# Projection block order, output projection's opening, and the expert loop's weight queue in a streaming encoder layer

## The chip, the cores and the metric

The kernel runs on one core of one Trainium2 chip. The metric is the device time of one execution in microseconds (us); the time before is 1338.39 us, the median of 3 runs (1334.17 to 1347.03). The engines are TensorE (PE; PEld is its weight load), VectorE (DVE), ScalarE (ACT), GpSimd (POOL) and SyncE (SP), which here issues transfers. An engine's own program is strictly in order, and engines wait for one another and for transfers on semaphores.

## The reference

One layer for two streams, a prompt (16 learned tokens and 1024 more) and 32 new samples with a cache of 2048 positions; width 1024, all in float32.

```
xn = rms_norm(h); sb_q, sb_k, sb_v, df_q, df_k, df_v = split(xn @ w_in)   # six blocks of 512 columns
df_q, df_k = partial_rope(df_q), partial_rope(df_k)        # k and v rows are outputs as well
o_sb = stick_breaking(sb_q, sb_k, sb_v)                    # 8 heads of 64
o_df = rms_norm((softmax(1) - lam * softmax(2)) @ df_v)    # 4 heads of 128, lam from four vectors
h = h + concat(o_sb, o_df) @ w_out
xn = rms_norm(h)
expert = best of 4 groups, then the top 2 of its 8 experts  # 32 experts in all
h = h + sum over the two: gate * (silu(xn @ w_gate) * (xn @ w_up)) @ w_down
y = rms_norm(h)
```

## The kernel before

The 1072 rows are nine row tiles: eight of 128, and one of 48 (32 samples and the last 16 prompt rows). float32 products are done as three products of rounded parts, hi*hi, lo*hi and hi*lo: ACT makes the hi part (a copy that rounds), DVE the lo part (the difference), of activations and weights alike. The program is a row of stages, each a block with five engine programs; at a stage's end all engines wait for each other, so the slowest engine, or a transfer that a stage waits for, sets the start of the next.

`project` (0 to about 352 us) multiplies by `w_in` in twelve blocks of 256 columns, in the order of the table `KINDS`, two blocks for each kind. For a block, `products(u)` on PE does one row tile after another; ACT copies the result to `nat`; for df q and df k DVE applies the rotary embedding; for q and k PE transposes the tile (`transpose_qk`) and DVE keeps it (`keep_qT`). The rows of k and v are stored by POOL. PE transposes unit u-1 after the products of unit u. `w_dram[:, ..., BW * b:BW * b + BW]` (L295) ties the weight columns to the block's number. After the loop DVE computes lambda (L519 to L527).

`attend` (359.5 on) is the prompt's attention; `stacked` (to 722.7) that of the samples and the tail rows, whose results go to the DRAM tensor `mix_scratch` in ten stores on SP, all behind a wait for the last of six results (`o_kept`, L1156 to L1163).

`mix_out` (722.7 to 871.1) is the output projection, residual, norm and router. For each row tile t: ACT and POOL compute the norm of the differential half (`sub`), DVE applies it to `mixt`; PE transposes this half (`transpose`), ACT and DVE make its hi and lo parts (`keep_T`; the stick-breaking half is already transposed in `mixT_sb` and needs only the parts); then `outputs(t, n)` multiplies by column half n of `w_out`, 24 matmuls for 8 row chunks of the weights. `split_w(i)` makes hi and lo parts of a quarter of `w_out`. The right half of `w_out` is loaded here, as one 2 MB transfer.

`route` (871.1 to 907.5) sorts rows into 33 tiles of up to 128 rows of one expert each. `experts` (907.5 to 1282.1) then runs over the tiles. SP loads `w_gate`, `w_up` and `w_down` of a tile's expert, 1 MB each, into rings of buffers; before each it waits for the transfer issued last but one, so that two are outstanding. POOL gathers the tile's rows (`next_gather`: a copy of the 128 indices to `token_idx`, then an indirect DMA into `xg`) and scatters the result `y` to `expert_rows` (`scatter`); both copies of indices are followed by a semaphore wait. In the loop POOL issues gather t, then scatter t-3. PE transposes `xg` (`psXe`), multiplies by gate and up weights (`psG`), and by the down weights (`psYe`). ACT's order in an iteration t is written out: parts of gate weights, sigmoid, parts of x, parts of up weights, `keep_y(t - 2)`, `split_down(t - 1)`, `keep_hT(t - 1)`. `keep_y(t - 2)` copies the result out of PSUM and waits for the scatter of the tile before to have landed, since there is one `y`. `combine` (to the end) adds both experts' rows, the residual and the last norm.

Of the kernel before, what the change touches and what calls it, by code (L numbers as in the profile page):

```python
# [184 lines left out]
def project(nc, A, g, st, sb, sem):  # L185
# [7 lines left out]
    KINDS = [("sb", "q"), ("sb", "k"), ("sb", "v"), ("df", "q"), ("df", "k"), ("df", "v")]  # L193
# [83 lines left out]
    def _(sp):  # L277
# [12 lines left out]
        def load_w(b, half):  # L290
            i = 2 * b + half
            before = [j for j in range(i) if w_slot(j) == w_slot(i)]
            if before:
                sp.wait_ge(w_lo_ready, before[-1] + 1)
            sp.dma_start(w[w_slot(i)], w_dram[:, chunks(half), BW * b:BW * b + BW]).then_inc(w_in[i % 4], 16)  # L295
# [123 lines left out]
    def _(dve):  # L419
# [77 lines left out]
        for u, (b, t) in enumerate(units):  # L497
# [11 lines left out]
            if u == first_unit[2]:  # L509
# [5 lines left out]
                red.then_inc(lam_sum, 1)  # L515

# [14 lines left out]
    def _(pe):  # L531
# [47 lines left out]
        for u, (b, t) in enumerate(units):  # L579
# [454 lines left out]
def stacked(nc, A, g, st, sb, sem):  # L1034
# [88 lines left out]
    def _(sp):  # L1123
# [32 lines left out]
        sp.wait_ge(o_kept, NJ)  # L1156
        sp.dma_start(g["mixd"][top:top + NS, 0:512], mix8[0:NS, 0:512]).then_inc(mix_stored, 16)
        sp.dma_start(g["mixd"][top:NTOK, 512:D], mix8[:, 512:D]).then_inc(mix_stored, 16)
        for p in range(HP):
            for half in range(2):  # L1160
# [3 lines left out]
                    .then_inc(mix_stored, 16)  # L1164
        sp.wait_ge(mix_stored, 160)
# [287 lines left out]
def load_expert(sp, nc, A, g, e):  # L1453
# [4 lines left out]
    if e >= 1:  # L1458
        sp.wait_ge(g["up_in"], 16 * e)
    sp.dma_start(gu[:, e % GRING, 0], A["w_gate"][0, e].rearrange("(p c) f -> p c f", c=KC)).then_inc(g["gate_in"], 16)  # L1460
    if e >= 1:
        sp.wait_ge(g["down_in"], 16 * e)
    sp.dma_start(gu[:, e % GRING, 1], A["w_up"][0, e].rearrange("(p c) f -> p c f", c=KC)).then_inc(g["up_in"], 16)
    sp.wait_ge(g["gate_in"], 16 * (e + 1))
# [4 lines left out]
def mix_out(nc, A, g, st, sb, sem):  # L1469
# [33 lines left out]
    r_full, r_kept = sem(st, "r_full"), sem(st, "r_kept")  # L1503
# [24 lines left out]
    def _(sp):  # L1528
# [7 lines left out]
        def load_x(t):  # L1536
# [11 lines left out]
        sp.dma_start(w[1][:, :, :], A["w_out"][0].rearrange("(c p) n -> p c n", p=P)[:, :, 512:D]) \  # L1548
            .then_inc(g["w_out_in"], 16)
# [52 lines left out]
    def _(act):  # L1602
# [8 lines left out]
        def split_w(i):  # L1611

            n, c = i // 2, slice(4 * (i % 2), 4 * (i % 2) + 4)
            act.wait_ge(g["w_out_in"], 16 * (n + 1))
            nc.scalar.activation(wh[n][:, c, :], w[n][:, c, :], ACT.Copy).then_inc(w_hi_ready, 1)

        def keep_T(use):
# [3 lines left out]
            if use[0] == "m" and use[1] < FULL:  # L1621
                t = use[1]
                nc.scalar.activation(mh[t % 2][:, 0:4, :], g["mixT_sb"][:, :, P * t:P * t + P], ACT.Copy)
# [17 lines left out]

        split_w(0)
        split_w(1)
        sub(0)
        keep_T(("m", 0))
        split_w(2)
        sub(1)
        split_w(3)
# [13 lines left out]
    def _(dve):  # L1662
# [22 lines left out]
        def keep_T(use):  # L1685
            u = use_of[use]
            m = rows_of(use[1])
            if use[0] == "m":
                dve.wait_ge(T_act, u + 1)
                for n in range(2):  # L1690
# [41 lines left out]
        then(nc.vector.memset(g["logits"][:, :, :], 0.0))  # L1732
        split_w(0)
        split_w(1)
        dve.wait_ge(gsub_in, 16)
        then(nc.vector.tensor_scalar(gsub[:, :], gsub[:, :], 1.0 - LAM_INIT, None, ALU.mult))
        sub(0)
        keep_T(("m", 0))
        split_w(2)
        sub(1)  # L1740
        split_w(3)
# [16 lines left out]
    def _(pe):  # L1758
# [17 lines left out]
        def outputs(t, n):  # L1776
            m = rows_of(t)
            u = use_of[("m", t)]
            if n == 0:
# [4 lines left out]
            for c in range(KC):  # L1784
# [6 lines left out]
            if n == 1:  # L1791
# [15 lines left out]

        transpose(("m", 0))
        for t in range(NT + 1):
            if 0 < t < NT - 1:  # L1810
                transpose(("m", t + 1))
            if t < NT:
                outputs(t, 0)
            if t == 0:
                transpose(("m", 1))
            if t >= 1:
                transpose(("x", t - 1))
            if t < NT:
                outputs(t, 1)
            if t >= 1:  # L1820
                router(t - 1)
# [13 lines left out]
def route(nc, A, g, st, sb, sem):  # L1835
# [43 lines left out]
    g_sub, g_exp, d_sub, d_exp = (sem(st, n) for n in ("g_sub", "g_exp", "d_sub", "d_exp"))  # L1879
# [17 lines left out]
    def _(dve):  # L1897
# [22 lines left out]
        V.tensor_tensor(ge[:, :, :], GL, gm[:, :, 0:1].to_broadcast([P, NT, NG]), ALU.subtract).then_inc(g_sub, 1)  # L1920
# [13 lines left out]
        V.tensor_tensor(dd[:, :], em[:, :, 1], em[:, :, 0], ALU.subtract).then_inc(d_sub, 1)  # L1934
# [530 lines left out]
```

## Time and profile before

| | |
|---|---|
| median of 3 runs | 1338.39 us |
| the profiled execution | 1336.64 us, its span 1334.8 us, mean granted PE clock 0.929 |
| PE busy | 1126.8 us, 84% of the span |
| DVE, ACT, POOL busy | 721.1, 588.4, 320.1 us |
| moved by DMA | 204.64 MB, 168.46 of it by the queue of SP, 35.09 by POOL's |

The page divides the span by engine. The shares are means over stages: in the projection PE is nearly always busy and the DMA engines mostly idle, in the expert loop both are near 0.9. So what an edit is worth must be read in its own stage. A row of the timeline gives the start, the duration, the engine, the line, what is written and read, and in brackets how long the engine had been idle and what released it; a releaser named PEq or POOLq is a sequencer at a stage's start. Windows give the busy time of every engine in a stretch, and the mean share of the sixteen DMA engines.

### The profile page before, as it was taken

The page shows a single profiled execution, that of the slowest core. Times are in us where ns is not written, and L with a number is a line of the kernel's source. Part 1 is how long each engine was busy: PE and PEld are TensorE (multiplying, and loading weights), DVE is VectorE, ACT ScalarE, POOL GpSimd, SP SyncE. Part 2 cuts the span into 40 slices and gives each one's busy share as a digit, 9 for nine tenths or more (in the row PEclk, how much of TensorE's full clock was granted, in tenths as well). Part 3 has the DMA queues.
Part 4 walks back from the last instruction along what each step waited for, and adds up shares of the span by engine and source line. Part 5 has one row for each costly group of instructions (what it writes and reads, how often), then busy time and mean ns, then how long its engine had stood idle before and what let it go on. Part 6 is the DMA issues. An engine that isn't in the chain of part 4 may idle for free. (4 is left out here: it accounts for less than half of the span.)

```text
span 1334.8 us, 22637 instructions
## 1 busy us (share of the span) xinstructions
PE 1126.8 (84%) x8231; PEld 910.4 (68%) x8231; DVE 721.1 (54%) x1296; ACT 588.4 (44%) x1090; POOL 320.1 (24%) x438
## 2 busy tenths in 40 slices
PE   5999999999679999997884999837999989888810
PEld 4999999999546666665564788635767767666600
DVE  4432114431156777774552554385778767766636
ACT  4421221121135676764542322105777766666512
POOL 1101210112122334673000211102222222222224
PEclk9999999999879999998987899957999999999955
DMA  5312221121230000002854431076999989988455
GB/s 182 117 35 71 75 87 43 56 73 59 83 132 9 9 10 10 17 10 70 299 157 152 131 113 44 32 289 239 340 334 330 337 315 326 324 317 314 178 198 212
DMA packets 76158, 204.64 MB, mean 153 GB/s; under 512 B 13657, under 2 KB 34393, under 8 KB 67632
## 3 DMA queue, kind: packets, MB, share of 16 engines
q1 hardware_dynamic: 60416, 168.46, 36.2%
q0 software_dynamic: 15664, 35.09, 7.3%
q8 instruction: 55, 0.90, 0.3%
q14 instruction: 23, 0.19, 0.0%
HBM read 183.97 MB, written 37.09 MB: 166 GB/s over the span
## 5 line engine op out<-in xcount | busy, mean ns | idle before, releaser
L559 PE MATMUL psP<-w_hi,xn_hi 128*128 128x256 f32 (+1 forms) x864 | 248.4, 288 | 3.5 <-DVE xn_lo L444 2.0
L559 PE MATMUL psP<-w_lo,xn_hi 128*128 128x256 f32 (+1 forms) x864 | 243.0, 281 | 0.0
L559 PE MATMUL psP<-w_hi,xn_lo 128*128 128x256 f32 (+1 forms) x864 | 242.1, 280 | 0.0
L559 PEld LDWEIGHTS psP<-w_hi,xn_hi 128*128 128x128 f32 (+1 forms) x864 | 156.6, 181 | 4.6 <-DVE xn_lo L444 2.4
L559 PEld LDWEIGHTS psP<-w_lo,xn_hi 128*128 128x128 f32 (+1 forms) x864 | 156.8, 182 | 0.0
L559 PEld LDWEIGHTS psP<-w_hi,xn_lo 128*128 128x128 f32 (+1 forms) x864 | 156.6, 181 | 0.0
L2298 DVE TENSOR_TENSOR gu_lo<-w_gu,gu_hi 128x768 fp32r<-128x768 f32 x132 | 120.2, 952 | 60.3 <-ACT gu_hi L2221 60.3
L2221 ACT ACTIVATE gu_hi<-w_gu 128x768 fp32r (+1 forms) x132 | 104.3, 844 | 96.2 <-DMA w_gu<-in_w_up 56.3
L355 ACT ACTIVATE nat<-psP 128x256 f32<-128x256 f32 (+1 forms) x104 | 40.0, 385 | 233.9 <-PE psP L559 233.9
L2286 DVE TENSOR_TENSOR down_lo<-w_dn,down_hi 128x1024 fp32r<-128x1024 f32 x66 | 77.9, 1222 | 37.8 <-ACT down_hi L2229 36.0
L973 DVE TENSOR_TENSOR_SCAN E<-E,edge 128x257 f32<-128x257 f32 (+7 forms) x32 | 82.0, 2562 | 20.5 <-POOL E L715 20.5
L2172 PE MATMUL psG<-gu_hi,xg_hi 128*128 128x512 f32 x198 | 81.3, 411 | 0.0
L720 POOL TENSOR_TENSOR rZ<-Z,minus_one 128x2 f32<-128x2 f32 x32 | 54.0, 1688 | 109.8 <-ACT Cb L931 109.8
L2172 PE MATMUL psG<-gu_hi,xg_lo 128*128 128x512 f32 x198 | 77.9, 393 | 0.0
L2172 PE MATMUL psG<-gu_lo,xg_hi 128*128 128x512 f32 x198 | 77.3, 390 | 0.0
L2163 PE MATMUL psG<-w_gu,xgT 128*128 (+1 forms) x132 | 65.2, 617 | 12.7 <-DVE hid L2281 9.6
L803 PE MATMUL psZd<-kT_df,qT_df 64*128 64x352 f32 (+9 forms) x224 | 52.4, 548 | 21.2 <-DVE Cb L994 11.4
L2229 ACT ACTIVATE down_hi<-w_dn 128x1024 fp32r (+1 forms) x66 | 66.2, 1060 | 0.0
L1789 PE MATMUL psYm<-wo_hi,mT_hi 128*128 128x512 f32 (+1 forms) x144 | 59.0, 410 | 2.7 <-issue 2.7
L2187 PE MATMUL psYe<-down_hi,hT_hi 128*128 128x512 f32 x132 | 55.1, 417 | 5.5 <-DVE hT_lo L2291 4.9
L1789 PE MATMUL psYm<-wo_lo,mT_hi 128*128 128x512 f32 (+1 forms) x144 | 57.3, 398 | 0.0
L1789 PE MATMUL psYm<-wo_hi,mT_lo 128*128 128x512 f32 (+1 forms) x144 | 57.3, 398 | 0.0
(319 smaller groups left out, 2350.4 us busy)
## 6 DMA issues: line engine op xcount, KB each, us to landing
w_gu<-in_w_gate SPq DMA_DIRECT2D x33, 1024.0 KB
w_gu<-in_w_up SPq DMA_DIRECT2D x33, 1024.0 KB, 7.4
w_dn<-in_w_down SPq DMA_DIRECT2D x33, 1024.0 KB, 7.5
w<-in_w_in SPq DMA_DIRECT2D x18, 512.0 KB, 3.5
y<-expert_rows SPq DMA_DIRECT2D x16, 512.0 KB, 6.4
Kc<-in_cache_sb_k SPq DMA_DIRECT2D x4, 1024.0 KB, 6.5
Vc<-in_cache_sb_v SPq DMA_DIRECT2D x8, 512.0 KB, 7.9
Kc<-in_cache_diff_k SPq DMA_DIRECT2D x4, 1024.0 KB, 9.3
```

The costliest lines, as they stand in the source:

```text
L559: last = nc.tensor.matmul(psP[0:m, u % NPS, 0:BW], x[:, c, tok], y[b % 2][:, c, :], start=first, stop=final)
L720: nc.gpsimd.tensor_tensor(rZ[:, 2 * j:2 * j + 2], Z[:, 2 * j:2 * j + 2], minus[:, :], ALU.pow) \
L803: last = nc.tensor.matmul(psZd[:, h, 0:b - a], g["qT_df"][d, r, m0:m0 + P], g["kT_df"][d, r, a:b], start=True, stop=(b <= m0))
L973: nc.vector.tensor_tensor_scan(u[:, ::-1], u[:, ::-1], edge[:, EDGE - n:EDGE + n + 1], 1.0, ALU.mult, ALU.max).then_inc(scanned, 1)
L1789: last = nc.tensor.matmul(psY[0:m, t % 2, 512 * n:512 * n + 512], x[t % 2][:, c, 0:m], y[n][:, c, :], start=first, stop=final)
L2163: nc.tensor.matmul(out, xgT[:, c, :], gu5[:, ds(slot, 1), :, c, :], start=(c == 0), stop=False)
L2172: last = nc.tensor.matmul(psG[:, :].rearrange("p (g f) -> p g f", g=2), x[:, k, :], w[:, half, :, c, :], start=False, stop=final)
L2187: last = nc.tensor.matmul(psY[:, n, :], x[:, c, :], w[:, c, 512 * n:512 * n + 512], start=first, stop=final)
L2221: nc.scalar.activation(gh[:, half:half + 1, x], gu5[:, ds(slot, 1), x, c:c + HALF, :], ACT.Copy).then_inc(gh_ready, 1)
L2229: nc.scalar.activation(dh[:, c:c + 1, :], dn4[:, ds(slot, 1), c, :], ACT.Copy).then_inc(dh_ready, 1)
L2286: nc.vector.tensor_tensor(dl[:, c:c + 1, :], dn4[:, ds(slot, 1), c, :], dh[:, c:c + 1, :].bitcast(F32), ALU.subtract).then_inc(dl_ready, 1)
L2298: nc.vector.tensor_tensor(gl[:, half:half + 1, x], gu5[:, ds(slot, 1), x, c:c + HALF, :], gh[:, half:half + 1, x].bitcast(F32), ALU.subtra ...
```

## The change

It has six parts.

1. `KINDS` now runs sb q, sb k, sb v, df k, df v, df q; the columns of `w_in` are looked up in `COLUMNS`, the old order. After the loop, PE transposes the last unit and DVE keeps it, since the last block is now a q block.
2. In `stacked` nine of the ten stores wait for two results only, and one store of 32 x 1024 waits for all six.
3. In `mix_out` the right half of `w_out` is loaded as two transfers. The hi and lo parts of the first tile's stick-breaking half are made first. The first two tiles' products are issued in halves of four weight chunks, tile 0's first half ahead of its transposes. ACT and DVE split the weights in another order: `split_w(3)` goes ahead of `sub(1)`, `sub(0)` ahead of `split_w(1)`.
4. In `route` two pairs of semaphores become one pair.
5. In the weight loads of `load_expert` and of the loop each transfer waits for the transfer of its own kind one tile before, so that three are outstanding.
6. In the loop `next_gather` copies the indices ahead of its wait for `xT_full`; ACT does `split_down(t - 1)` ahead of `keep_y(t - 2)`.

```diff
@@ -190,7 +190,8 @@
-    KINDS = [("sb", "q"), ("sb", "k"), ("sb", "v"), ("df", "q"), ("df", "k"), ("df", "v")]
+    COLUMNS = [("sb", "q"), ("sb", "k"), ("sb", "v"), ("df", "q"), ("df", "k"), ("df", "v")]
+    KINDS = [("sb", "q"), ("sb", "k"), ("sb", "v"), ("df", "k"), ("df", "v"), ("df", "q")]
     BW = 256
@@ -292,7 +293,8 @@
                 sp.wait_ge(w_lo_ready, before[-1] + 1)
-            sp.dma_start(w[w_slot(i)], w_dram[:, chunks(half), BW * b:BW * b + BW]).then_inc(w_in[i % 4], 16)
+            col = 512 * COLUMNS.index(kind_of(b)) + BW * (b % 2)
+            sp.dma_start(w[w_slot(i)], w_dram[:, chunks(half), col:col + BW]).then_inc(w_in[i % 4], 16)
@@ -513,6 +515,7 @@
                 red.then_inc(lam_sum, 1)
+        keep_qT(len(units) - 1)
@@ -582,6 +585,7 @@
                 transpose_qk(u - 1)
+        transpose_qk(len(units) - 1)
@@ -1153,15 +1157,16 @@
         top = FULL * P
-        sp.wait_ge(o_kept, NJ)
-        sp.dma_start(g["mixd"][top:top + NS, 0:512], mix8[0:NS, 0:512]).then_inc(mix_stored, 16)
-        sp.dma_start(g["mixd"][top:NTOK, 512:D], mix8[:, 512:D]).then_inc(mix_stored, 16)
+        sp.wait_ge(o_kept, 2)
+        sp.dma_start(g["mixd"][top + NS:NTOK, 512:D], mix8[NS:LAST, 512:D]).then_inc(mix_stored, 16)
         for p in range(HP):
                     .then_inc(mix_stored, 16)
+        sp.wait_ge(o_kept, NJ)
+        sp.dma_start(g["mixd"][top:top + NS, :], mix8[0:NS, :]).then_inc(mix_stored, 16)
         sp.wait_ge(mix_stored, 160)
@@ -1456,12 +1461,13 @@
     if e >= 1:
-        sp.wait_ge(g["up_in"], 16 * e)
+        sp.wait_ge(g["gate_in"], 16 * e)
     sp.dma_start(gu[:, e % GRING, 0], A["w_gate"][0, e].rearrange("(p c) f -> p c f", c=KC)).then_inc(g["gate_in"], 16)
     if e >= 1:
+        sp.wait_ge(g["up_in"], 16 * e)
+    sp.dma_start(gu[:, e % GRING, 1], A["w_up"][0, e].rearrange("(p c) f -> p c f", c=KC)).then_inc(g["up_in"], 16)
+    if e >= 1:
         sp.wait_ge(g["down_in"], 16 * e)
-    sp.dma_start(gu[:, e % GRING, 1], A["w_up"][0, e].rearrange("(p c) f -> p c f", c=KC)).then_inc(g["up_in"], 16)
-    sp.wait_ge(g["gate_in"], 16 * (e + 1))
     sp.dma_start(dn[:, e % DRING], A["w_down"][0, e].rearrange("(c p) n -> p c n", p=P)).then_inc(g["down_in"], 16)
...
@@ -1545,8 +1552,9 @@
         sp.dma_start(gsub[:, :], A["subln_g"].broadcast_to([P, DFV])).then_inc(gsub_in, 16)
-        sp.dma_start(w[1][:, :, :], A["w_out"][0].rearrange("(c p) n -> p c n", p=P)[:, :, 512:D]) \
-            .then_inc(g["w_out_in"], 16)
+        for c, done in ((slice(0, 4), w_right_in), (slice(4, 8), g["w_out_in"])):
+            sp.dma_start(w[1][:, c, :], A["w_out"][0].rearrange("(c p) n -> p c n", p=P)[:, c, 512:D]) \
+                .then_inc(done, 16)
@@ -1611,8 +1619,14 @@
             n, c = i // 2, slice(4 * (i % 2), 4 * (i % 2) + 4)
-            act.wait_ge(g["w_out_in"], 16 * (n + 1))
+            if i == 2:
+                act.wait_ge(w_right_in, 16)
+            else:
+                act.wait_ge(g["w_out_in"], 16 * (n + 1))
             nc.scalar.activation(wh[n][:, c, :], w[n][:, c, :], ACT.Copy).then_inc(w_hi_ready, 1)
+
+        def keep_sticks(t):
+            return nc.scalar.activation(mh[t % 2][:, 0:4, :], g["mixT_sb"][:, :, P * t:P * t + P], ACT.Copy)
@@ -1620,7 +1634,8 @@
                 t = use[1]
-                nc.scalar.activation(mh[t % 2][:, 0:4, :], g["mixT_sb"][:, :, P * t:P * t + P], ACT.Copy)
+                if t >= 1:
+                    keep_sticks(t)
                 nc.scalar.activation(mh[t % 2][:, 4:8, :], psT[:, 1, :].rearrange("p (c m) -> p c m", c=4),
@@ -1639,13 +1654,14 @@
+        keep_sticks(0).then_inc(first_kept, 1)
         split_w(0)
+        sub(0)
         split_w(1)
-        sub(0)
         keep_T(("m", 0))
         split_w(2)
+        split_w(3)
         sub(1)
-        split_w(3)
         for t in range(NT + 1):
@@ -1687,7 +1703,7 @@
                 dve.wait_ge(T_act, u + 1)
-                for n in range(2):
+                for n in range(1 if use[1] == 0 else 0, 2):
                     c = slice(4 * n, 4 * n + 4)
@@ -1730,15 +1746,18 @@
         then(nc.vector.memset(g["logits"][:, :, :], 0.0))
+        dve.wait_ge(first_kept, 1)
+        nc.vector.tensor_tensor(ml[0][:, 0:4, :], g["mixT_sb"][:, :, 0:P], mh[0][:, 0:4, :].bitcast(F32),
+                                ALU.subtract).then_inc(first_kept, 1)
         split_w(0)
-        split_w(1)
         dve.wait_ge(gsub_in, 16)
         sub(0)
+        split_w(1)
         keep_T(("m", 0))
         split_w(2)
+        split_w(3)
         sub(1)
-        split_w(3)
         for t in range(NT + 1):
@@ -1773,22 +1792,24 @@
-        def outputs(t, n):
+        def outputs(t, n, half=None):
             m = rows_of(t)
             u = use_of[("m", t)]
-            if n == 0:
+            if half == 0:
+                pe.wait_ge(first_kept, 2)
+            elif n == 0:
                 pe.wait_ge(T_act, u + 1)
                     pe.wait_ge(h_ready, t - 1)
-            for c in range(KC):
+            for c in range(KC) if half is None else range(4 * half, 4 * half + 4):
                 if t == 0 and c % 4 == 0:
                                             y[n][:, c, :], start=first, stop=final)
-            if n == 1:
+            if n == 1 and half != 0:
                 last.then_inc(y_full, 1)
@@ -1805,20 +1826,21 @@
+        outputs(0, 0, 0)
         transpose(("m", 0))
-        for t in range(NT + 1):
-            if 0 < t < NT - 1:
+        outputs(0, 0, 1)
+        outputs(0, 1, 0)
+        transpose(("m", 1))
+        outputs(0, 1, 1)
+        for t in range(1, NT + 1):
+            if t < NT - 1:
                 transpose(("m", t + 1))
                 outputs(t, 0)
-            if t == 0:
-                transpose(("m", 1))
-            if t >= 1:
-                transpose(("x", t - 1))
+            transpose(("x", t - 1))
             if t < NT:
                 outputs(t, 1)
-            if t >= 1:
-                router(t - 1)
+            router(t - 1)
...
@@ -2086,11 +2108,10 @@
             e = sp.value_load(g["tile_expert"][0:1, ds(t, 1)], min_val=0, max_val=NE - 1)
-            for last_but_one, tiles_in, sem_in, dst, src in ((up_in, t, gate_in, gu5[:, ds(t % GRING, 1), 0], wg),
-                                                             (down_in, t, up_in, gu5[:, ds(t % GRING, 1), 1], wu),
-                                                             (gate_in, t + 1, down_in, dn4[:, ds(t % DRING, 1)], wd)):
-                sp.wait_ge(last_but_one, tiles_in * 16)
-                sp.dma_start(dst, src[ds(e, 1)].rearrange("o p c f -> p o c f")).then_inc(sem_in, 16)
+            for done, dst, src in ((gate_in, gu5[:, ds(t % GRING, 1), 0], wg), (up_in, gu5[:, ds(t % GRING, 1), 1], wu),
+                                   (down_in, dn4[:, ds(t % DRING, 1)], wd)):
+                sp.wait_ge(done, t * 16)
+                sp.dma_start(dst, src[ds(e, 1)].rearrange("o p c f -> p o c f")).then_inc(done, 16)
@@ -2104,8 +2125,13 @@
             pool.wait_ge(x_in, t * 16)
+            nc.gpsimd.tensor_copy(g["token_idx"][:, :], g["slot_token"][:, ds(t, 1)]).then_inc(g["idx_copied"], 1)
+            pool.wait_ge(g["idx_copied"], t + 1)
             pool.wait_ge(xT_full, t)
-            gather_tile(pool, nc, g, t)
+            pool.sem_inc(turn, 1)
+            pool.indirect_dma_start(out=xg[:, :], out_offset=None, in_=g["xn2d"],
+                                    in_offset=bass.IndirectOffsetOnAxis(ap=g["token_idx"][:, 0:1], axis=0),
+                                    bounds_check=NTOK - 1, oob_is_err=False).then_inc(x_in, 16)
@@ -2261,8 +2287,8 @@
             split_gu(t, t % GRING, 1)
+            split_down(t - 1, (t - 1) % DRING)
             keep_y(t - 2)
-            split_down(t - 1, (t - 1) % DRING)
             keep_hT(t - 1)
         open_gate(before_last + 1)
```

The end of `project` on DVE. Here `lam` is lambda, `psQ` the transposed tile, and the branch leads to the next stage. Before:

```order
L475 COPY kT_df<-psQ 128x2x128 [waits qT_full]
L436 TENSOR_TENSOR w_lo<-w,w_hi 128x1024 [waits w_hi_ready]
L477 COPY kT_df<-psQ 128x2x16 [waits qT_full]
L478 COPY kTnew_df<-psQ 128x64
L436 TENSOR_TENSOR w_lo<-w,w_hi 128x1024 [waits w_hi_ready]
L519 TENSOR_TENSOR lam<-lam 128x1 [waits lam_exp]
L520 TENSOR_SCALAR lam<-lam 128x1 [waits dve_own]
L522 TENSOR_SCALAR lam<-const 128x1 [waits dve_own]
L523 SCALAR_TENSOR_TENSOR lam<-lam,const 128x1 [waits dve_own]
L526 TENSOR_SCALAR lam<-const 128x1 [waits dve_own]
L527 SCALAR_TENSOR_TENSOR lam<-lam,const 128x1 [waits dve_own]
```

And now:

```order
L477 COPY qT_df<-psQ 128x2x128 [waits qT_full]
L490 COPY qs_df_samp<-psQ 64x32 [waits qs_zeroed,qT_full]
L490 COPY qs_df_samp<-psQ 64x32 x3
L490 COPY qs_df_tail<-psQ 64x16 x4
L522 TENSOR_TENSOR lam<-lam 128x1 [waits lam_exp]
L523 TENSOR_SCALAR lam<-lam 128x1 [waits dve_own]
L525 TENSOR_SCALAR lam<-const 128x1 [waits dve_own]
L526 SCALAR_TENSOR_TENSOR lam<-lam,const 128x1 [waits dve_own]
L529 TENSOR_SCALAR lam<-const 128x1 [waits dve_own]
L530 SCALAR_TENSOR_TENSOR lam<-lam,const 128x1 [waits dve_own]
L148 UNCONDITIONAL_BRANCH [waits dve_own]
```

The six lambda operations stood behind a weight split of the last blocks and the copies of df k; now they stand behind the rotary operations and nine copies of the last two df q tiles, which wait for PE's transposes.

The end of `stacked` on SP; `mix` and `tmix` are results in SBUF. Before:

```order
L1143 DMA Vc<-in_cache_diff_v 128x4x256 [waits s_pv] x8
L1157 DMA mix_scratch<-mix 32x512 [waits s_o]
L1158 DMA mix_scratch<-mix 48x512
L1162 DMA mix_scratch<-tmix 16x64 x8
L156 UNCONDITIONAL_BRANCH [waits s_mix]
L1527 UNCONDITIONAL_BRANCH [waits barrier_Pool_Activation_PE_DVE_SP_release]
L1534 DMA mixt<-mix_scratch 128x512
```

And now:

```order
L1147 DMA Vc<-in_cache_diff_v 128x4x256 [waits s_pv] x8
L1161 DMA mix_scratch<-mix 16x512 [waits s_o]
L1165 DMA mix_scratch<-tmix 16x64 x8
L1169 DMA mix_scratch<-mix 32x1024 [waits s_o]
L156 UNCONDITIONAL_BRANCH [waits s_mix]
L1534 UNCONDITIONAL_BRANCH [waits barrier_Pool_Activation_PE_DVE_SP_release]
L1541 DMA mixt<-mix_scratch 128x512
```

Of the ten stores that stood behind one wait, nine now stand behind an earlier count of the same semaphore (`s_o`), and one behind the last.

The opening of `mix_out` on DVE; `wo_lo` is the lo part of a weight quarter, `mT_lo` that of the rows, `mixt` the normalised half. Before:

```order
L1682 TENSOR_TENSOR wo_lo<-w_out,wo_hi 128x2048 [waits wo_hi_ready,dve_own]
L1682 TENSOR_TENSOR wo_lo<-w_out,wo_hi 128x2048 [waits wo_hi_ready]
L1736 TENSOR_SCALAR gsub<-gsub 128x128 [waits gsub_in]
L1676 SCALAR_TENSOR_TENSOR mixt<-mixt,rs,gsub 128x128 [waits sub_rs,dve_own]
L1676 SCALAR_TENSOR_TENSOR mixt<-mixt,rs,gsub 128x128 x3
L1696 TENSOR_TENSOR mT_lo<-qT_sb,mT_hi 128x512 [waits m_T_act]
L1696 TENSOR_TENSOR mT_lo<-psTm,mT_hi 128x512
L1682 TENSOR_TENSOR wo_lo<-w_out_right,wo_hi 128x2048 [waits wo_hi_ready]
L1676 SCALAR_TENSOR_TENSOR mixt<-mixt,rs,gsub 128x128 [waits sub_rs]
L1676 SCALAR_TENSOR_TENSOR mixt<-mixt,rs,gsub 128x128 x3
L1682 TENSOR_TENSOR wo_lo<-w_out_right,wo_hi 128x2048 [waits wo_hi_ready]
```

And now:

```order
L1750 TENSOR_TENSOR mT_lo<-qT_sb,mT_hi 128x512 [waits m_first_kept,dve_own]
L1698 TENSOR_TENSOR wo_lo<-w_out,wo_hi 128x2048 [waits wo_hi_ready]
L1754 TENSOR_SCALAR gsub<-gsub 128x128 [waits gsub_in]
L1692 SCALAR_TENSOR_TENSOR mixt<-mixt,rs,gsub 128x128 [waits sub_rs,dve_own]
L1692 SCALAR_TENSOR_TENSOR mixt<-mixt,rs,gsub 128x128 x3
L1698 TENSOR_TENSOR wo_lo<-w_out,wo_hi 128x2048 [waits wo_hi_ready]
L1712 TENSOR_TENSOR mT_lo<-psTm,mT_hi 128x512 [waits m_T_act]
L1698 TENSOR_TENSOR wo_lo<-w_out_right,wo_hi 128x2048 [waits wo_hi_ready] x2
L1692 SCALAR_TENSOR_TENSOR mixt<-mixt,rs,gsub 128x128 [waits sub_rs]
L1692 SCALAR_TENSOR_TENSOR mixt<-mixt,rs,gsub 128x128 x3
L1712 TENSOR_TENSOR mT_lo<-qT_sb,mT_hi 128x512 [waits m_T_act]
```

One weight split now stands ahead of the first normalisation instead of two, the lo part of the sticks (from `qT_sb`) moved to the front, and both splits of the right half stand ahead of the second normalisation instead of one.

## Rows read from the trace of the kernel before

**Rows 1.** Windows: busy us (instructions) by engine; granted PE clock, DMA share, GB/s.

```profile
880.00:888.00 8.00, 2.29 (x4) 1.18 (x4) 6.49 (x25) 0.00 (x0) 0.00 (x0) 0.50 1.01 414
...
940.00:1240.00 300.00, 276.33 (x1232) 204.87 (x1232) 217.74 (x277) 208.54 (x305) 82.80 (x113) 1.00 0.92 327
...
943.74:955.30 11.56, 10.96 (x50) 8.04 (x49) 8.13 (x11) 9.82 (x14) 3.81 (x6) 1.00 0.97 336
...
1179.95:1192.95 13.00, 10.55 (x47) 7.61 (x48) 7.88 (x10) 7.37 (x12) 3.06 (x4) 1.00 0.84 293
```

**Rows 2.** Timeline (start, us, engine, line, operation) of SP: first and last gate load.

```profile
932.49 0.38 SPq L2093 DMA_DIRECT2D w_gu<-in_w_gate  x1
...
1238.78 0.34 SPq L2093 DMA_DIRECT2D w_gu<-in_w_gate  x1
```

**Rows 3.** Waits, 1067 to 1260: us in total, times, longest.

```profile
ACT gu_hi L2221 <- DMA w_gu<-in_w_up: 56.3, 16, 5.6
```

**Rows 4.** Timeline of the expert loop; in brackets idle time before, and what ended it.

```profile
937.35 1.04 PE L2145 MATMUL psXe<-const,xg 128*128 128x128 f32 x8
...
939.71 1.04 POOL L1829 DMA_INDIRECT xg<-normed_scratch,token_idx  x1 [0.89 <-POOL token_idx L1826]
...
943.70 1.03 ACT L2246 ACTIVATE y<-psYe 128x1024 f32<-128x1024 f32 x1 [2.72 <-DMA expert_rows<-y,idx]
...
946.97 0.20 PEld L2145 LDWEIGHTS psXe<-const,xg 128*128 128x128 f32 x2 [0.21 <-DMA xg<-normed_scratch,token_idx]
...
948.31 0.18 POOL L1826 COPY token_idx<-slot_token 128x1 int32 x1 [1.68 <-PE psXe L2145]
...
1258.57 0.49 PE L2145 MATMUL psXe<-const,xg 128*128 128x128 f32 x3
```

**Rows 5.** Timeline, end of the projection and start of the attention.

```profile
350.28 0.28 PE L559 MATMUL psP<-w_hi,xn_lo 128*48 128x256 f32 x1
...
359.50 0.51 POOL L726 MEMSET dv<- 1x512 f32 x1 [6.86 <-POOLq L148]
```

**Rows 6.** Timeline, 48-row unit of a df q block, a later copy behind it.

```profile
243.90 0.38 ACT L355 ACTIVATE nat<-psP 48x256 f32<-48x256 f32 x1 [2.63 <-PE psP L559]
...
244.81 0.18 DVE L463 TENSOR_TENSOR nat<-rot 48x32 f32<-48x32 f32 x1
...
246.84 0.32 PE L573 MATMUL psQ<-const,nat 48*128 48x48 f32 x2
...
247.97 0.79 DVE L488 COPY qs_df_samp<-psQ 64x32 f32<-64x32 f32 x4
...
248.77 0.73 DVE L488 COPY qs_df_tail<-psQ 64x16 f32<-64x16 f32 x4
```

**Rows 7.** Timeline of VectorE: first and last of six lambda operations.

```profile
307.94 0.15 DVE L519 TENSOR_TENSOR lam<-lam 128x1 f32<-128x1 f32 x1
...
308.94 0.22 DVE L527 SCALAR_TENSOR_TENSOR lam<-lam,const 128x1 f32<-128x1 f32 x1
```

**Rows 8.** Timeline, VectorE's first operation of the routing stage.

```profile
871.24 0.12 DVE L1912 MEMSET gpad<- 128x72 f32 x1 [1.03 <-PEq L165]
```

**Rows 9.** Timeline, end of the stacked part and opening of the output projection.

```profile
716.76 0.34 SPq L1157 DMA_DIRECT2D mix_scratch<-mix  x1
...
717.60 3.68 SPq L1162 DMA_DIRECT2D mix_scratch<-tmix  x8
...
722.70 0.35 SPq L1534 DMA_DIRECT2D mixt<-mix_scratch  x1
...
724.74 4.50 DVE L1682 TENSOR_TENSOR wo_lo<-w_out,wo_hi 128x2048 fp32r<-128x2048 f32 x2 [1.56 <-ACT wo_hi L1615]
...
735.50 0.76 PE L1789 MATMUL psYm<-wo_hi,mT_hi 128*128 128x512 f32 x1 [2.70 <-issue]
...
749.75 0.49 PE L1772 MATMUL psTm<-const,mixt 128*128 128x128 f32 x3
```

**Rows 10.** DMA issues, 716 to 723: KB, us from issue to landing.

```profile
mix_scratch<-mix SPq DMA_DIRECT2D x1, 96.0 KB, 1.9
```

More of the change, by code:

```diff
@@ L1502, in mix_out @@
     y_full, h_ready, h_sq, h_rs, xn_ready = (sem(st, n) for n in ("y_full", "h_ready", "h_sq", "h_rs", "xn2_ready"))
-    r_full, r_kept = sem(st, "r_full"), sem(st, "r_kept")
+    r_full, r_kept, first_kept = sem(st, "r_full"), sem(st, "r_kept"), sem(st, "m_first_kept")
+    w_right_in = sem(st, "w_right_in")
     xn_stored = [sem(st, f"xn_stored{i}") for i in range(2)]
@@ L1878, in route @@
     psMap = st.enter_context(nc.psum_tensor("psMap", [P, 512], F32))
-    g_sub, g_exp, d_sub, d_exp = (sem(st, n) for n in ("g_sub", "g_exp", "d_sub", "d_exp"))
+    subtracted, exponents = sem(st, "r_subtracted"), sem(st, "r_exponents")
     pairs_ready, counts_full, one_hot_ready, map_parts = (sem(st, n) for n in ("pairs", "counts", "one_hot", "map_parts"))
@@ L1919, in _ @@
         then(last)
-        V.tensor_tensor(ge[:, :, :], GL, gm[:, :, 0:1].to_broadcast([P, NT, NG]), ALU.subtract).then_inc(g_sub, 1)
+        V.tensor_tensor(ge[:, :, :], GL, gm[:, :, 0:1].to_broadcast([P, NT, NG]), ALU.subtract).then_inc(subtracted, 1)
         then(V.tensor_copy(gf[:, :], gi[:, :, 0]))
@@ L1933, in _ @@
         then(last)
-        V.tensor_tensor(dd[:, :], em[:, :, 1], em[:, :, 0], ALU.subtract).then_inc(d_sub, 1)
+        V.tensor_tensor(dd[:, :], em[:, :, 1], em[:, :, 0], ALU.subtract).then_inc(subtracted, 1)
         then(V.tensor_copy(ef[:, :, :], ei[:, :, 0:2]))
@@ L1946, in _ @@
             .then_inc(pairs_ready, 1)
-        dve.wait_ge(g_exp, 1)
+        dve.wait_ge(exponents, 1)
         then(V.reduce_sum(gw[:, :], ge[:, :, :], AX_X))
         then(V.reciprocal(gw[:, :], gw[:, :]))
-        dve.wait_ge(d_exp, 1)
+        dve.wait_ge(exponents, 2)
         then(V.tensor_scalar(gf[:, :], dd[:, :], 1.0, None, ALU.add))
@@ L2018, in _ @@
     def _(act):
-        act.wait_ge(g_sub, 1)
-        nc.scalar.activation(ge[:, :, :], ge[:, :, :], ACT.Exp).then_inc(g_exp, 1)
-        act.wait_ge(d_sub, 1)
-        nc.scalar.activation(dd[:, :], dd[:, :], ACT.Exp).then_inc(d_exp, 1)
+        act.wait_ge(subtracted, 1)
+        nc.scalar.activation(ge[:, :, :], ge[:, :, :], ACT.Exp).then_inc(exponents, 1)
+        act.wait_ge(subtracted, 2)
+        nc.scalar.activation(dd[:, :], dd[:, :], ACT.Exp).then_inc(exponents, 1)
     @blk.tensor
```

## The prediction

> **What bounds the kernel now.** I read the windows of the expert loop first, because it is the longest stage that the change touches and the only one with a cost paid thirty times. The reader is to see two things in [rows 1]. With weight loads alone (880 to 888) the sixteen DMA engines are full, 1.01 of their time at 414 GB/s, and there too only two 1 MB transfers were outstanding. In the loop (940 to 1240) the share is 0.92 at 327 GB/s, and it varies from tile to tile: 0.97 in the fullest interval between two gate loads, 0.84 in the emptiest. So full engines are not the whole limit; some 8% of their time is open.
>
> The issues of the weight loads say what a tile costs: gate loads run from 932.49 to 1238.78, twenty-seven intervals, 11.34 us each [rows 2]. PE could go faster: from the transposes at 937.35 to the next at 946.97 is 9.6 us, while thirty iterations to 1258.57 took 321.2 us, 10.7 each [rows 4]. In the second half ScalarE waits 56.3 us, in 16 tiles, for w_up to land [rows 3]. I read this as a loop that lives on a store of early weights for its first half and is then paced by the transfers. Whatever saves PE or ScalarE time inside it, without moving weights faster, comes back as a longer wait for w_up.
>
> The rest of the change sits at two stage boundaries, where every engine stops. There I read the timeline for the last work before all engines start again.
>
> **Part by part.** *Projection order.* PE's last product ends at 350.56, and POOL, idle since the last v store, starts the next stage at 359.50 [rows 5]: 8.94 us. The stage cannot end before the v stores have been issued and landed. In the change the last block is a q block, which stores nothing. What stands behind the last product then is in [rows 6], where the 48-row unit of a df q block does it: ScalarE's copy from 243.90 and the four rotary operations end at 244.99 (1.1 us); two PE transposes 0.32; four copies 0.79 and four 0.73. The lambda operations follow, six in a row from 307.94 to 309.16, 1.22 us, now uncovered [rows 7]. At another boundary the engines started 1.03 us after VectorE's last operation [rows 8]. The sum is 1.1 + 0.32 + 1.52 + 1.22 + 1.03 = 5.2 us, plus 0.2 for hand-overs, against 8.94: **3.5 us saved**. Bounds: if the empty part of the gap is a fixed price of the boundary, nothing; if hand-over is shorter, 4.5. I take 3.5, since the engines' start follows the last stores and these leave the end.
>
> *Stores of the stacked part.* SP issues the first of ten stores at 716.76 and the last of the eight small ones ends at 721.28; the next stage starts at 722.70 [rows 9]. Afterwards one store of 128 KB is left at 716.76. A 96 KB one lands in 1.9 us [rows 10]; with 0.2 more for size and 0.4 for the hand-over the start falls at about 719.2, **3.5 us saved** (bounds 2.5 and 4). The nine earlier stores now go out in the shadow of PE's last maps.
>
> *Opening of the output projection.* The first product starts 12.8 us into the stage (722.70 to 735.50), behind two weight splits on VectorE of 4.50 together and the normalisation of the other half of the rows [rows 9]. In the change twelve of its 48 products need only the sticks and the first quarter of the weights, so they can start after one split, at about 5 us. That is not a gain of 7.8 us: the third tile's transposes, now at 749.75, must wait for ScalarE and VectorE, which have the same operations to do as before, in another order, with one moved operation each. By my list of these operations, at the durations of the rows, the third transposes move from 27.05 us into the stage to some 26. **1 us saved**, with bounds from the same rows: 2 lost, since VectorE now does one split more (half of 4.50 us) before the second tile's rows are normalised; 3 saved, if the third transposes follow the first tile's products at once, which by the list end at about 24 us.
>
> *Third transfer.* Bounds from [rows 1]: nothing, if the engines that finish last are never idle; 27 x 11.34 x 0.08 = 25 us, if all open time is filled. If every interval became as full as the fullest, 11.34 x 0.92 / 0.97 = 10.76 us a tile, 27 x 0.58 = 16 us. I take half of it, **8 us**: the open time is partly that of transfers that were issued late, which the third one covers, and partly that of engines that have less to carry, which it does not. The PE pace of 9.6 leaves room for this.
>
> *Index copy and ScalarE's order.* A gather went out at 939.71, 2.36 us after the transposes of its turn [rows 4]; moving the copy and its semaphore ahead takes about 1.05 us of this away. The split of the down weights now fills time in which ScalarE stood idle, 2.72 us before one copy of y [rows 4]. Neither is on the path while weights pace the loop, so I count 0. If the cover goes, the gather is worth up to 1 us an iteration, and in the other direction the copy of y, and with it POOL's scatter, comes later by what the split takes, where ScalarE had no idle time before it; POOL had 1.68 us free before its next gather [rows 4].
>
> *Merged semaphores in the routing* move no work: 0.
>
> Sum: 3.5 + 3.5 + 1 + 8 = 16 us off the profiled execution's 1336.64 us: 1320.6. That execution lies 1.75 us under the median of the three runs shown, 1338.39; I predict **1321 us**.
>
> **A rule against the third transfer.** In the loop the share differs by interval although every interval moves the same three weights [rows 1], so what differs is the rows that gathers and scatters put on the engines. The Trainium skill, page "DMA: Bandwidth & Descriptors", section "The descriptor swizzle", states for a 128-partition transfer that engines 0 to 7 write partitions 0 to 63 and engines 8 to 15 the others. By that, a tile of up to 64 rows would load one half of the engines, and that half, never idle, would set the pace; a deeper queue would then give nothing, and the sum would be 1328.6. No row here shows single engines.
>
> **Rivals.** *The busiest engines are full already*: the third transfer only waits longer in its queue. For it: 0.92 is a mean over sixteen engines, and two outstanding transfers fill them when no gather runs [rows 1]. Against it: an interval at 0.97 exists, and the one at 0.84 moved no more. The time is 1336.6 - 8 = 1328.6.
>
> *All open time is filled*: 25 us instead of 8, 1303.6. For it: w_up is what is waited for [rows 3]. Against it: no interval reached 1.
>
> *Gathers starve, slower than before.* Place: the xg transfer of the expert loop. A gather was issued at 939.71 and PE had its rows at 946.97, 7.26 us later, and lost 0.21 us on it [rows 4], so it is about as long as it may be. With three transfers ahead of it instead of two it could take 3/2 of this, 10.9 us. The next gather is issued about 1.35 us after the transposes (946.97 to 948.31, [rows 4]), so an iteration would be 12.2 us, 1.5 over the present 10.7; thirty of them cost 45 us, and the time is 1336.6 - 8 + 45 = 1373. It decides from a landing of 9.4 us, where an iteration equals the present mean. Against it: the small transfers go through another queue. The same page, section "Queues, rings and completion order", says that an engine takes turns between its queues packet by packet; by that a gather's rows would not stand behind the third transfer and nothing would be lost.
>
> *The first boundary doesn't move*, because its empty part belongs to the boundary: 3.5 us less gain, 1324; this is inside the ranges of the cases above.
>
> **How the numbers follow.** A change of 1%, 13.4 us, is about what a measurement of this kernel can tell from none. Forecast, partial filling (the third transfer gives 4 to 14 us, 1314 to 1325): chance 0.43. Nothing from the third transfer (1325 to 1332): 0.32. All filled (1300 to 1313): 0.17. Gathers starve: 0.08. The range 1304 to 1336 leaves out about half of the third case and all of the fourth. Faster by over 1% means below 1325.0: nearly all of the first case and all of the third, less a little for boundaries that give less, 0.54; within 1%, 0.39; slower, 0.07.
>
> **What would show it.** In the changed profile: the gap between PE's last projection product and the first operation of the attention near 5.4 us; the output projection starting some 2.4 us after the last store's issue, its first product near 5 us and its third transposes near 26 us into the stage; 27 gate intervals of about 11.0 us with the loop's DMA share near 0.95; the wait for w_up well below 56 us; gathers landing no later than 8.5 us. The prediction is wrong in its largest term if the share stays at 0.92, and in its sign if PE's waits for xg grow past the waits for w_up that they replace.

## The result, and the profile after

The changed kernel takes 1303.95 us (median of 4 runs, 1302.65 to 1307.21) against 1338.22 (4 runs, 1334.17 to 1347.03): 34 us less, ratio 0.9725, 95% interval 0.9687 to 0.9764. It was forecast faster, by 17 us; the time lies just under the range.

The profiled execution of the changed kernel is the slowest of its four, 1307.21 us with a span of 1305.4, so 29.4 us of span are seen to go. By the starts of the stages they go like this: 3.6 us at the end of the projection (359.50 to 355.90); 7.0 in attention and stacked part together (363.2 to 356.2); 1.8 in the output projection (148.5 to 146.7); 17.3 between the first and the last transposes of the expert loop, 33 iterations (351.0 to 333.7); the routing is 0.3 longer.

The timeline of the changed kernel at the first boundary, which answers to [rows 5], [rows 6] and [rows 7]:

```profile
350.79 0.28 PE L562 MATMUL psP<-w_hi,xn_lo 128*48 128x256 f32 x1
...
351.10 0.38 ACT L357 ACTIVATE nat<-psP 48x256 f32<-48x256 f32 x1 [2.63 <-PE psP L562]
...
353.40 0.73 DVE L490 COPY qs_df_tail<-psQ 64x16 f32<-64x16 f32 x4
...
355.17 0.22 DVE L530 SCALAR_TENSOR_TENSOR lam<-lam,const 128x1 f32<-128x1 f32 x1
...
355.90 0.51 POOL L730 MEMSET dv<- 1x512 f32 x1 [57.29 <-POOLq L148]
```

From PE's last product (ends at 351.07) to the next stage are 4.8 us, where there were 8.9. The work that now stands there ends at 355.39, and the engines start 0.5 us later; POOL has been idle for 57 us. The long empty stretch before was GpSimd's own: a DRAIN, with which its part of the stage ends, right behind its last store. Before, and after:

```profile
L148 POOLq DRAIN  x1: 6872/6872/6872, 352.4 to 352.4; - x1
```

```profile
L148 POOLq DRAIN  x1: 6873/6873/6873, 298.4 to 298.4; - x1
```

It takes 6.87 us in both kernels (duration in ns, then its start). Before, it ends at 359.3 and the next stage starts at 359.50; in the changed kernel GpSimd's last store of the stage is issued at 298.12, and the DRAIN behind it is over long before PE ends.

The timeline at the second boundary and in the output projection's opening, which answers to [rows 9]:

```profile
709.75 0.30 SPq L1169 DMA_DIRECT2D mix_scratch<-mix  x1
...
712.08 0.35 SPq L1541 DMA_DIRECT2D mixt<-mix_scratch  x1
...
717.01 0.77 PE L1810 MATMUL psYm<-wo_hi,mT_hi 128*128 128x512 f32 x1 [7.88 <-DVE wo_lo L1698]
...
723.48 0.47 PE L1810 MATMUL psYm<-wo_hi,mT_hi 128*128 128x512 f32 x1 [1.46 <-ACT mT_hi L1639]
...
731.37 0.66 PE L1791 MATMUL psTm<-const,mixt 128*128 128x128 f32 x4 [1.44 <-DVE mixt L1692]
...
736.94 0.44 PE L1791 MATMUL psTm<-const,mixt 128*128 128x128 f32 x2 [2.15 <-DVE mixt L1692]
```

One store is left after the last result, and the stage starts 2.33 us after its issue, where it was 5.94 after the first of ten. The first product comes 4.9 us into the stage instead of 12.8. PE then waits in pieces, as its brackets show, and the third tile's transposes come 24.9 us in, against 27.05.

The expert loop in windows from 20 us after the first gate load of the loop to the last one, and these two loads, which answer to [rows 1] and [rows 2]:

```profile
942.00:1194.00 252.00, 244.95 (x1097) 184.21 (x1097) 200.07 (x250) 191.69 (x275) 76.62 (x100) 0.99 0.97 362
```

```profile
921.74 0.38 SPq L2114 DMA_DIRECT2D w_gu<-in_w_gate  x1
...
1194.05 0.35 SPq L2114 DMA_DIRECT2D w_gu<-in_w_gate  x1
```

A tile's weights now come every 10.09 us, not every 11.34, and the DMA engines are nearly full, 0.97 for 0.92. What remains of the waits, from the first transposes to the last (us in total, times, longest), answers to [rows 3]:

```profile
ACT y L2272 <- DMA expert_rows<-y,idx: 29.0, 25, 2.4
...
PEld psXe L2171 <- DMA xg<-normed_scratch,token_idx: 22.3, 19, 7.6
...
PE psXe L2171 <- DMA xg<-normed_scratch,token_idx: 8.0, 8, 1.9
```

There is no wait for w_up any more. The floor of the loop, 33 times the 9.67 us of an iteration in which PE waits for nothing, is 319 us; 333.7 lies 15 above it, 8.0 of that in PE's own waits for gathered rows, the last line.

### The profile page after: what moved, and what is told of

Its sections match the earlier page's. It is cut to its first block and busy times, and to the rows that moved or that the text cites. A ratio compares the mean times of both kernels' runs of the same rounds, so it can differ in the third digit from the quotient of the medians.

```text
span 1305.4 us, 22579 instructions
## 1 busy us (share of the span) xinstructions
PE 1124.0 (86%) x8231; PEld 910.9 (70%) x8231; DVE 726.1 (56%) x1296; ACT 594.1 (46%) x1090; POOL 320.0 (25%) x438
## 5 line engine op out<-in xcount | busy, mean ns | idle before, releaser
L438 DVE TENSOR_TENSOR w_lo<-w,w_hi 128x1024 fp32r<-128x1024 f32 x18 | 22.1, 1226 | 97.0 <-ACT w_hi L331 97.0
```

## The experiments

The theory after the result: the third transfer alone made the loop's gain (A). The rival: the busiest DMA engines were full, and part 6 made it (B). Ratios below are to the kernel before on the same chip, with 95% intervals; "the loop" is the time from its first transposes to its last, 33 iterations, in each kernel's profiled execution. Executions of one loop differ: 351.0 before and 357.2 in e4, 333.7 in the changed kernel and 329.7 in e5. So a few microseconds between two of these lengths show nothing.

**Third transfer alone, and all but it.**

```diff
 # e1: in before, the loop's loads (and those of load_expert likewise)
...
-                sp.wait_ge(last_but_one, tiles_in * 16)
...
+                sp.wait_ge(done, t * 16)
...
 # e2: the changed kernel with the reverse
```

> The kernel before with part 5 alone (three weight transfers outstanding). Theory A (the third transfer fills the open time of the DMA engines): the loop's DMA share rises from 0.92 to about 0.97, the wait of ScalarE for w_up falls from 56 us to under 10, and the loop is 13 to 17 us shorter; total ratio 0.988 to 0.990. Theory B (the busiest engines were full, and the loop gained by the earlier gathers and by ScalarE's order): ratio 0.997 to 1.002, share still 0.92.

> The changed kernel with two outstanding weight transfers again (part 5 undone, all others kept). Theory A: 13 to 17 us slower than the changed kernel, ratio to before about 0.985 to 0.988 with the boundaries' gain of 12 us left, the wait for w_up back at 40 to 60 us. Theory B: within 3 us of the changed kernel, ratio 0.973 to 0.976.

Alone it gave 0.9913 (0.9878 to 0.9949), loop 339.3 for 351.0 us. Taken out of the change, the rest gave 0.9928 (0.9894 to 0.9961), loop 358.3. The windows of the two loops, e1 and e2:

```profile
958.00:1215.00 257.00, 247.65 (x1101) 182.79 (x1100) 194.48 (x251) 186.25 (x275) 70.54 (x100) 1.00 0.95 357
```

```profile
947.00:1238.00 291.00, 265.50 (x1160) 195.55 (x1159) 209.27 (x265) 199.87 (x290) 78.64 (x105) 0.98 0.89 318
```

So the third transfer is worth 11.7 us in the loop of the kernel before, but 24.6 beside the other parts; both lie outside the 13 to 17 us expected under (A). (A) holds in that the transfer does fill open time, (B) falls, and neither says why the two differ. In the waits of e1, over the loop:

```profile
DVE down_lo L2286 <- ACT down_hi L2229: 73.5, 31, 3.6
ACT y L2246 <- DMA expert_rows<-y,idx: 73.1, 28, 3.6
...
PEld psYe L2187 <- DVE down_lo L2286: 8.2, 10, 1.2
...
PE psYe L2187 <- DVE down_lo L2286: 5.9, 9, 1.0
...
ACT gu_hi L2221 <- DMA w_gu<-in_w_up: 1.0, 1, 1.0
```

The wait for w_up went from 56.3 us [rows 3] to 1.0, and another took its place: ScalarE waits 73.1 us, for 18.4 in the kernel before, for the scatter to land before it copies y, the split of the down weights stands behind that, VectorE waits for the split and PE for VectorE. That line over the loop of before:

```profile
ACT y L2246 <- DMA expert_rows<-y,idx: 18.4, 13, 2.9
```

**Without part 6, and the front (parts 1 to 4) alone.**

```diff
 # e3: the changed kernel, ScalarE's loop (and the index copy likewise behind xT_full)
-            split_down(t - 1, (t - 1) % DRING)
             keep_y(t - 2)
+            split_down(t - 1, (t - 1) % DRING)
 # e4: before with the edits of project, stacked, mix_out and route only
```

> The changed kernel with part 6 undone (index copy behind the wait again, split of the down weights behind the copy of y again). If part 6 is worth nothing by itself, as predicted with weights as the pace: ratio to before 0.973. If, with weights no longer the pace, the gathers bound the loop: about 0.5 us an iteration, 10 to 17 us slower than the changed kernel, ratio 0.980 to 0.986, and PE's waits for xg two or three times as long.

> The kernel before with parts 1 to 4 alone, the expert loop as before. By the terms predicted, 3.5 + 3.5 + 1 = 8 us less, ratio 0.994. By the trace after, 3.6 at the first boundary, 3.6 at the stores, 2 at the opening, and 3.4 more if the TensorE clock's higher level in the stacked part comes with the change each time: 9 to 12.6 us, ratio 0.9905 to 0.993.

e3 gave 0.9817 (0.9764 to 0.987), loop 342.6; e4 0.9893 (0.9837 to 0.9948), loop 357.2. Part 6 is worth some 12 us beside the third transfer. PE's waits for xg in e3 are 8.0 us, as in the changed kernel, and not two or three times as long, so the gathers do not explain it. From e4 to e2 part 6 adds nothing to the front (357.2 and 358.3). The second theory: third transfer and part 6 each free what binds once the other is there. Whether it is the index copy or ScalarE's order, e6 and e7 tell.

**Part 6 in two, the change again, and a shorter ring.**

```diff
 # e6: the changed kernel, POOL's next_gather: index copy and its wait (in gather_tile) behind xT_full again
             pool.wait_ge(x_in, t * 16)
-            nc.gpsimd.tensor_copy(g["token_idx"][:, :], g["slot_token"][:, ds(t, 1)]).then_inc(g["idx_copied"], 1)
-            pool.wait_ge(g["idx_copied"], t + 1)
             pool.wait_ge(xT_full, t)
...
+            gather_tile(pool, nc, g, t)
 # e7: the changed kernel, ScalarE's order alone as in e3
 # e8: the changed kernel with four buffers for down weights
-DRING = 5
+DRING = 4
...
+                if done is down_in:
+                    sp.wait_ge(y_full, t - (DRING - 1))
...
-        sp.wait_ge(gu_full, 1)
-        load_expert(sp, nc, A, g, GRING)
-        with sp.Fori(DRING, tiles(sp)) as t:
-            sp.wait_ge(y_full, t - (DRING - 1))
+        with sp.Fori(GRING, tiles(sp)) as t:
+            sp.wait_ge(gu_full, t - (GRING - 1))
```

> The changed kernel once more, beside the next three on one chip. The ratio should fall in 0.969 to 0.976 again. In its profile of the first time TensorE's clock stayed at its higher level at the end of the stacked part, where the five other profiles so far show the lower one for some 13 us; if that was an accident of one execution, attention and stacked part together last 361 to 363 us here and not 356.

> The changed kernel with the index copy behind its wait again; ScalarE's new order is kept. If the earlier gather is what part 6 gives: 9 to 13 us slower than the changed kernel, ratio 0.979 to 0.983. If ScalarE's order is: within 3 us of it, ratio 0.972 to 0.976.

> The changed kernel with the split of the down weights behind the copy of y again; the early index copy is kept. If the earlier gather is what part 6 gives: within 3 us of the changed kernel, ratio 0.972 to 0.976. If ScalarE's order is, because the split then stands behind the wait for the scatter (70 us of such waits with the old order, 29 with the new): 9 to 13 us slower, ratio 0.979 to 0.983.

> The changed kernel with four buffers for down weights instead of five, so that these may be loaded one tile less ahead. If transfers with three outstanding have room to spare, the loop keeps its length and the ratio is 0.970 to 0.977; if the store of early weights is still used up, waits for w_down or w_up of 10 us and more come back, ratio 0.980 or more.

The change again gave 0.9721 (0.9658 to 0.9784), loop 329.7. Without the index copy 0.9733 (0.967 to 0.9795), loop 329.4: it is worth nothing that can be measured. Without ScalarE's order 0.9835 (0.9777 to 0.9892), loop 338.4: it is the order. On their chip the four times of e7 (1313.9 to 1321.7 us) all lie above the eight of e5 and e6 (1300.0 to 1312.4). Two timelines show how. ScalarE in e3, with the old order:

```profile
1043.14 1.02 ACT L2267 ACTIVATE y<-psYe 128x1024 f32<-128x1024 f32 x1 [2.76 <-DMA expert_rows<-y,idx]
1044.06 1.99 ACT L2250 ACTIVATE down_hi<-w_dn 128x1024 fp32r x2
```

And in e6, with the new one:

```profile
1046.91 2.01 ACT L2250 ACTIVATE down_hi<-w_dn 128x1024 fp32r x2 [0.40 <-PE psYe L2208]
1050.20 1.03 ACT L2267 ACTIVATE y<-psYe 128x1024 f32<-128x1024 f32 x1 [1.27 <-DMA expert_rows<-y,idx]
```

The 2 us of the split fill the wait for the scatter instead of following it. e8 gave 0.9803 (0.9741 to 0.9866), loop 336.4, the ratio expected of a store that is used up; but w_up and w_down were not waited for, so the wait expected did not come. ScalarE's wait for the scatter rose to 50.1 us and PE's for xg to 13.0. Why a shorter ring lengthens these is not shown.

**The two parts together, the order alone, one step more, the old opening.**

```diff
 # e9: before with the edits of e1 and ScalarE's new order; e10: before with the order alone
 # e11: the changed kernel
-            keep_y(t - 2)
             keep_hT(t - 1)
+            keep_y(t - 2)
 # e12: the changed kernel, mix_out as before; of PE's opening
-        outputs(0, 0, 0)
         transpose(("m", 0))
-        outputs(0, 0, 1)
-        outputs(0, 1, 0)
-        transpose(("m", 1))
-        outputs(0, 1, 1)
-        for t in range(1, NT + 1):
-            if t < NT - 1:
+        for t in range(NT + 1):
+            if 0 < t < NT - 1:
...
```

> The kernel before with the third transfer and ScalarE's new order, and nothing else. If these two make the loop's gain together (each frees what binds once the other is there), the 33 iterations last 328 to 335 us against 351, and the ratio is 0.983 to 0.988. If parts of the front help the loop, it stays near that of the third transfer alone: 339 us, ratio 0.990 to 0.993.

> The kernel before with ScalarE's new order alone, two transfers outstanding. With weights as the pace it should give nothing, as predicted: ratio 0.996 to 1.004, ScalarE's wait for w_up still 45 us or more. If the order gives what it gives beside the third transfer (7 to 13 us), ratio 0.990 to 0.995, and the two parts simply add.

> The changed kernel with one step more in the same direction: the hi part of the hidden rows, too, ahead of the copy of y, so that nothing of the tile stands behind the wait for the scatter. If that wait still costs PE something, 2 to 6 us less, ratio 0.966 to 0.970. If the copy of y now comes too late, for PE's next down products need its PSUM and POOL's scatter follows it, the loop is 2 to 10 us longer, 0.974 to 0.980.

> The changed kernel with the output projection's old opening (part 3 undone). Predicted worth: 1 us, bounds 3 gained and 2 lost; the ratio stays at 0.971 to 0.976, and the output projection lasts 147 to 149 us in the profile against 146.7.

e9 gave 0.9805 (0.9768 to 0.9841), loop 328.8: the whole gain of the loop, 22 us, without any edit of the front and without the index copy. e10 gave 0.9972 (0.993 to 1.0015), no change clear of noise, and its loop was no shorter (365.0). The windows of the loop in e9 and in e10:

```profile
960.00:1208.00 248.00, 245.07 (x1101) 183.26 (x1100) 200.97 (x250) 192.82 (x276) 70.21 (x100) 1.00 0.99 368
```

```profile
949.00:1249.00 300.00, 267.67 (x1169) 195.44 (x1168) 208.22 (x264) 199.06 (x291) 83.75 (x106) 0.99 0.89 313
```

With both, the DMA engines are at 0.99 and PE is busy 245 of 248 us; with the order alone they are at 0.89, and the wait for w_up is what it was or more:

```profile
ACT gu_hi L2221 <- DMA w_gu<-in_w_up: 69.4, 21, 6.1
```

e9 differs from e1 in ScalarE's order alone. Of the waits that e1 showed these are left in e9:

```profile
ACT y L2246 <- DMA expert_rows<-y,idx: 26.4, 26, 1.5
...
DVE down_lo L2286 <- ACT down_hi L2229: 11.5, 29, 0.4
```

PE no longer waits for the split of the down weights, which is 5.9 of the 10.5 us between the loops of e1 and e9.

e11 gave 0.9687 (0.965 to 0.9725), which lies in the range expected of a gain. But the change gave 0.9725 and 0.9721 on two other chips, the intervals overlap, its median of 1305.65 us is no less than their 1303.95 and 1305.57, and the loop is 332.4. No gain is shown. e12 gave 0.9737 (0.9694 to 0.9781); its output projection lasted 148.3 us, against 146.7 to 147.5 in the nine profiles with the new opening.

## Why the prediction was wrong

*The sign and the front were right.* The first boundary was forecast at 3.5 us and gave 4.1 by PE's last product. The empty part left with the stores, as forecast, so the rival that keeps it falls. But the reason given, that the start follows the landing of the last stores, is not what stood there: the last one, of 16 KB, was issued at 352.14 and landed 1.7 us later, and the rest was the DRAIN, as long when nothing waits for it. The stores were forecast at 3.5 and gave 3.6 (5.94 to 2.33). The opening was forecast at 1 us; the stage is 146.9 us on average in nine profiles with it and 148.1 in five without, of which one, 147.2 in e1, lies among the nine.

*The step on the third transfer was mis-sized.* "I take half of it, 8 us." It gave 11.7 to 14.6 us in the loop with ScalarE's old order (before to e1, e4 to e3) and 25 to 29 with the new one (e2 to the two profiles of the change; 24 between the medians of e10 and e9, 1344.58 and 1320.73). Alone, as e1 has it, that is within the 4 to 14 us of the forecast case: with 11.7 for 8 the sum would be 1316.9 us, well inside the range. This step alone did not fail the prediction. The halving rested on engines that have less to carry and would stay idle whatever is queued. No row showed such engines, and the loop reached a share of 0.99 in e9. The rival drawn from the Trainium skill ("DMA: Bandwidth & Descriptors", "The descriptor swizzle"), that a half of the engines was never idle, falls with it: the mean over sixteen engines could not reach 0.99 with a half that idles.

*The step that failed outright is the 0 for part 6.* "Neither is on the path while weights pace the loop, so I count 0." That is what e10 measures, and there it is true. But the same sum let the third transfer take the weights off the path, and kept the 0. ScalarE's order is then worth 10.5 us in the loop from e1 to e9, 13 from e3 to e6, and 5 to 9 from e7 to the two profiles of the change; with 11.7 and 10.5 the sum would be 1306.4 us. The row for it stood in [rows 4]: ScalarE idle for 2.72 us before a copy of y, with the split behind it. I also priced PE's room by 9.6 us an iteration and did not ask which engine would be next to bind between 11.34 and 9.6: it was the scatter's landing, through ScalarE.

*All open time is filled* stood at 1303.6 us, and the median is 1303.95. That the two agree is partly luck. This rival had 25 us from the third transfer by itself, which gave 11.7 and a share of 0.95 (e1); the share went to 0.97 and 0.99 only with ScalarE's new order, and 3.4 us of the profiled difference are of another kind, told in the last section. What it had right is that the open time could be filled.

*The slower rival did not come.* With three transfers ahead, a gather's median landing went from 7.2 to 7.7 us in the stretch from 940 to 1200, not to 10.9. Before, and after:

```profile
w_gu<-in_w_up SPq DMA_DIRECT2D x23, 1024.0 KB, 7.4
xg<-normed_scratch,token_idx POOLq DMA_INDIRECT x25, 7.2
```

```profile
w_gu<-in_w_up SPq DMA_DIRECT2D x26, 1024.0 KB, 9.8
...
xg<-normed_scratch,token_idx POOLq DMA_INDIRECT x25, 7.7
```

That agrees with the rule of the Trainium skill cited against this rival (same page, "Queues, rings and completion order"), that an engine takes turns between its queues: the weights themselves wait longer, w_up 9.8 us from issue to landing in place of 7.4. The 0 for the index copy is borne out by e6.

*What the sum had no term for* is the stacked part, 3.4 us beyond the stores in the profile after; the last section shows what it is.

## What to carry to other kernels

Where one edit takes the pace away from a resource, cost every other edit of that loop a second time as if that resource were free: an edit that is worth 0 alone was worth as much as the one that is worth something alone. An in-order engine should do what needs nothing late ahead of what waits for a transfer. A share of 0.92 of the DMA engines, with a consumer that waits for transfers, was open time here that a deeper queue filled to 0.95 and, with ScalarE's order, to 0.99; measure a third transfer before discounting it. Where an engine's stores end a stage, look for its DRAIN behind them before blaming the boundary.

## What the runs showed of the hardware that was not expected

*GpSimd's DRAIN.* The one at the end of the projection takes 6.87 or 6.88 us in all fourteen profiles, whether GpSimd's part ends with the stage or over 50 us ahead of it. At the end of the expert loop GpSimd has another, 5.45 us in all fourteen, and there the change leaves it on the path. In the changed kernel it begins at 1247.8, when the last scatter has landed, and the last stage starts at 1253.53:

```profile
L178 POOLq DRAIN  x2: 4711/5082/5454, 890.5 to 1247.8; - x2
```

```profile
1253.53 0.10 POOL L2394 MEMSET nh<- 128x1 f32 x1 [7.35 <-POOLq L178]
```

The other one of this line ends the routing. At the other stage ends GpSimd's DRAIN takes 0.04 to 0.86 us. What the long ones wait for is not shown.

*The clock.* At the end of the stacked part TensorE's clock is low in some executions and not in others, whatever the kernel. Windows of before:

```profile
690.00:695.00 5.00, 3.03 (x19) 2.31 (x20) 3.83 (x14) 1.47 (x7) 0.00 (x0) 0.86 0.43 145
695.00:700.00 5.00, 5.00 (x31) 4.25 (x30) 0.70 (x2) 2.09 (x2) 0.00 (x0) 0.50 0.10 15
700.00:705.00 5.00, 5.00 (x37) 4.14 (x38) 0.85 (x2) 0.00 (x0) 0.00 (x0) 0.50 0.61 195
```

And of the changed kernel at the same work:

```profile
686.40:691.40 5.00, 2.63 (x14) 0.70 (x12) 1.56 (x6) 4.07 (x7) 0.00 (x0) 1.00 0.91 287
691.40:696.40 5.00, 4.76 (x48) 3.83 (x44) 2.88 (x10) 2.12 (x2) 0.00 (x0) 1.00 0.03 7
696.40:701.40 5.00, 5.00 (x69) 4.34 (x68) 1.60 (x6) 0.52 (x2) 0.00 (x0) 1.00 0.75 237
```

Before, PE had just waited (busy 3.03 of 5 us) and then ran some 13 us at 0.50, the lower of its two levels, 1.2 GHz; after, it had waited as long and stayed at 1.00. Of fourteen profiles nine have the low stretch there, and five have not: the changed kernel both times, e7, e11, and e10, which has the stacked part of before. Attention and stacked part last 355.9 to 357.3 us in the four of these with the new stores and 360.0 to 363.0 in the others with them. With the old stores they last 359.5 us in e10 and 363 to 368 in the three with the stretch. So some 3 to 8 us of an execution go with it. Of the profiled difference 3.4 us are this and not the change's work: e10, whose stages here are those of before, is as much as 3.7 us shorter by it. What decides it is open.
